# The opening of an encoder block on eight cores: row 0 of h in halves, another order of the first weights and of the first operands' low halves

## The chip, the cores and the metric

The kernel runs on the 8 cores of one Trainium2 chip, each for itself: every core computes 128 of the 1024 tokens and, so that its attention has the 512 tokens before its own, the first feed-forward layer of 640 tokens (T = 640, TT = 5 tiles of 128). The metric is device time in microseconds of the slowest core. A core has five engines with a queue each: PE (TensorE), DVE (VectorE), ACT (ScalarE), POOL (GpSimd) and SP (SyncE), which only issues DMAs here. They wait for each other by semaphores.

## The reference, cut to what matters

```python
mod = (silu(c) @ w_ada + b_ada).reshape(B, 3, 3, D_MODEL)      # shift, scale, gate of three sub-layers
h = rms_norm(x, g0) * (1 + scale0) + shift0                    # D_MODEL = 1024
g, u = split(h @ w_ffn1_in)                                    # 1024 x 5632
x = x + 0.5 * (1 + gate0) * ((silu(g) * u) @ w_ffn1_out)       # 2816 x 1024
# then the mixer (attention and short convolution), a second feed-forward layer, a final norm
```

All of it is float32. The kernel reaches that precision by splitting each operand of a matmul into a high part (what the reduced float32 format holds) and a low part (the rest), and by adding three products: high by high, low by high, high by low.

## The kernel before, in words

**Weights.** They come in chunks of 128 x 1024 (512 KB). A chunk is two blocks of 128 x 512. ACT casts a block to its high part (`split_hi`, L676), DVE subtracts that to get the low part (`split_lo`, L1001). There are 4 slots for raw chunks and rings of 10 blocks for the parts.

**The vectors of `mod`.** Each 128 of their 9216 entries come from 128 x 1024 of `w_ada`, one DMA, which DVE multiplies by the row silu(c) and sums (`ada_sum`, L1010). The first 16 (numbers 0 to 15) are scale and shift of the eight rows of h in the order K_ORDER; row i needs numbers 2i and 2i + 1. Six buffers hold `w_ada` tiles at first: two of its own, one in the last slot of the ring of high parts, one in that of low parts, two in the buffers of the weight sums. SP issues numbers 0 to 15, ACT the later ones (L755), each once the `ada_sum` that frees its buffer is done; from number 16 on two buffers are left. The table ADA_AT tells behind which block the later `ada_sum`s run.

**The opening.** x comes by tokens in five tiles. ACT squares and sums each (L683), POOL takes the power, DVE scales (L1039), PE transposes (L1553), DVE and ACT copy the result into h_f (L1044, L690). A row of h is 128 channels of 640 tokens: ACT multiplies it by the scale and adds the shift (L708), then casts its two halves of 320 tokens to high parts (L712), DVE makes the low parts (`first_low`, L1055) and counts `op_ready`, two for a row. PE then multiplies: a unit (i, j) is row i by a 128 x 128 tile for output j, 6 matmuls of 320 columns (`first_units`, L1562). Outputs 0 and 1 are gate and up of hidden tile G = 0, outputs 2 and 3 those of G = 1; there are 8 x 4 units. Between them PE transposes the identity a few times (`keep_warm`, L1539), a filler without a result. Once all rows are there (`hf_done` = 8), POOL (L587) and DVE (L1172) make sums and differences of rows, t1 to t4, which the seven-product scheme needs from hidden tile G = 4 on. ACT casts them (L816), DVE makes their low parts (L1176).

**The hidden tiles.** For G = 2 and 3 PE has 32 units of the same kind, and then the first down projection: 8 outputs m, 4 tiles each. A hidden tile is silu(gate) by ACT (L788), times up by DVE (L1132, it counts `hid_done`), cast by ACT (L779, high part), low part by POOL (L616) or, for the last of a group, by DVE (L1181, `hid_ready`). Four pairs of PSUM banks are all that there is: G = 2 uses those of G = 0, so PE waits for G = 0 to be multiplied (`hid_done` 1) before it begins G = 2. In the down projection PE does three of four tiles of outputs 0 and 1, waits for `hid_done` 4, does those of output 2, waits for `hid_ready` 4, and goes on. DVE adds each output to x (L1193), which until then has come by channels in four DMAs (L527). POOL makes the weight sums of the scheme from G = 4 on (L603).

## Time and profile before

| | |
|---|---|
| median of the 2 runs shown | 721.01 us (714.0 and 728.02) |
| time of the profiled execution | 712.4 us |
| span of its slowest core, first to last instruction | 710.6 us |
| spans of its eight cores | 705.8 to 710.6 us |
| PE busy | 676.7 us, 95% |
| DVE busy | 586.9 us, 83% |
| ACT busy | 333.5 us, 47% |
| POOL busy | 259.8 us, 37% |
| chain that ended last | PE 78%, DVE 11%, DMA 3%, issue 3%, ACT 3% |

The profile shows one execution, on its slowest core unless another is named. Times are counted from the first instruction of that core. The span leaves 1.8 us of the profiled execution's 712.4 us outside. Busy shares are means over stages: they say that PE carries the kernel, not where it waits. Matmuls overlap, so their distance is to be read from the starts, not from the durations.

### The profile page before, as it was taken

Reading aid. Unit: us, or ns where it says so; the run is one execution under the profiler, and the core shown is the slowest. Engines: PE = TensorE matmul, PEld = TensorE weight load, DVE = VectorE, ACT = ScalarE, POOL = GpSimd, SP = SyncE. Lnnn points to the kernel's source line nnn. Section 1 sums busy time; section 2 is a strip of 40 time slices with the busy share of each in tenths; the row PEclk is TensorE's granted clock in tenths of the full one; section 3 lists DMA queues with packets and bytes.
Section 4 is the critical chain, followed back from the end, with each engine's and each line's share of the span. In section 5 each row is a group of like instructions: output and inputs, shape, how many; then the busy total and the mean of one; then the engine's idle time right before and its main releaser. Section 6 shows DMA issues by size and latency. Waiting matters only on the chain.

```text
span 710.6 us, 10802 instructions; the slowest of 8 cores (705.8 to 710.6 us)
## 1 busy us (share of the span) xinstructions
PE 676.7 (95%) x4144; PEld 631.1 (89%) x4144; DVE 586.9 (83%) x771; ACT 333.5 (47%) x532; POOL 259.8 (37%) x165
## 2 busy tenths in 40 slices
PE   4699989999999999999999999999999988999995
PEld 4599979999999999999999999998888777787873
DVE  3998988999688989899878997678536798899986
ACT  4646422445213542245421444265525545988772
POOL 1006524572334524175133451441006643143342
PEclk9999999999999999999999999999999999999998
DMA  8989436235443454524544437239723549999980
GB/s 242 340 266 323 165 131 220 93 99 217 160 149 119 178 178 149 178 90 172 185 149 149 149 119 234 92 85 307 232 91 111 168 152 313 342 317 328 345 280 30
DMA packets 37923, 135.83 MB, mean 191 GB/s; under 512 B 4433, under 2 KB 4945, under 8 KB 37744
## 3 DMA queue, kind: packets, MB, share of 16 engines
q1 hardware_dynamic: 29520, 105.25, 44.9%
q10 hardware_dynamic: 8064, 29.36, 12.7%
q8 instruction: 33, 0.54, 0.3%
q0 software_dynamic: 288, 0.52, 0.3%
q14 instruction: 18, 0.15, 0.1%
HBM read 134.08 MB, written 0.52 MB: 189 GB/s over the span
## 4 chain that ended last, share of the span: by engine, by line
PE 78%; DVE 11%; DMA 3%; issue 3%; ACT 3%; POOL 1%; ACTq 0%; SPq 0%; POOLq 0%; DVEq 0%
PE pair L1467 74%; DVE w_lo L1001 4%; DVE ada L1010 1%; DMA x_tok<-xt 1%; DMA raw<-weights 1%; DVE ada_ring L1010 1%; PE pair L1782 1%; DVE op_lo L1176 1%; PE pair L1750 1%; DVE op_lo L1055 1%; ACT w_hi L676 1%; ACT h_f L708 1%; PE pair L1775 1%; DVE op_f L1172 1%; DMA ada_ring<-w_ada 1%
## 5 line engine op out<-in xcount | busy, mean ns | idle before, releaser
L1001 DVE TENSOR_TENSOR w_lo<-raw,w_hi 128x512 fp32r<-128x512 f32 (+1 forms) x200 | 233.7, 1186 | 44.8 <-ACT w_hi L676 44.0
L676 ACT CAST w_hi<-raw 128x512 fp32r<-128x512 f32 (+1 forms) x212 | 170.9, 818 | 143.9 <-PE pair L1467 117.1
L1467 PE MATMUL pair<-op_hi,w_hi 128*128 128x320 f32 x600 | 186.4, 311 | 2.3 <-DVE op_lo L1055 1.5
L1467 PE MATMUL pair<-op_hi,w_lo 128*128 128x320 f32 x600 | 185.9, 310 | 0.0
L1467 PE MATMUL pair<-op_lo,w_hi 128*128 128x320 f32 x600 | 185.9, 310 | 0.0
L1467 PEld LDWEIGHTS pair<-op_hi,w_hi 128*128 128x128 f32 x600 | 113.1, 189 | 3.3 <-DVE op_lo L1055 1.7
L1467 PEld LDWEIGHTS pair<-op_hi,w_lo 128*128 128x128 f32 x600 | 113.1, 188 | 0.0
L1467 PEld LDWEIGHTS pair<-op_lo,w_hi 128*128 128x128 f32 x600 | 113.1, 188 | 0.0
L1467 PE MATMUL pair<-hid_hi,w_hi 128*128 128x320 f32 (+2 forms) x352 | 109.3, 310 | 3.1 <-DVE sil L1132 1.7
L1467 PE MATMUL pair<-hid_hi,w_lo 128*128 128x320 f32 (+2 forms) x352 | 108.8, 309 | 0.0
L1467 PE MATMUL pair<-hid_lo,w_hi 128*128 128x320 f32 (+2 forms) x352 | 108.7, 309 | 0.0
L603 POOL TENSOR_TENSOR wsum<-raw 128x512 f32<-128x512 f32 x36 | 62.7, 1742 | 104.7 <-DVE w_lo L1001 88.8
L1010 DVE CUSTOM_DVE_ANT_0 ada_ring<-ada_ring,s_row,sm 128x1024 f32<-128x1024 f32 x62 | 86.2, 1390 | 7.8 <-DMA ada_ring<-w_ada 7.8
L676 ACT CAST w_hi<-wsum 128x512 fp32r<-128x512 f32 x72 | 44.5, 621 | 93.6 <-PE pair L1467 78.7
L1467 PE MATMUL pair<-w_hi,h_hi 128*128 128x512 f32 x216 | 85.9, 398 | 1.2 <-DVE w_lo L1001 0.7
L1467 PE MATMUL pair<-w_hi,h_lo 128*128 128x512 f32 x216 | 84.3, 390 | 0.0
L1467 PE MATMUL pair<-w_lo,h_hi 128*128 128x512 f32 x216 | 84.1, 389 | 0.0
L1001 DVE TENSOR_TENSOR w_lo<-wsum,w_hi 128x512 fp32r<-128x512 f32 x72 | 75.6, 1057 | 0.0
L1467 PEld LDWEIGHTS pair<-hid_hi,w_hi 128*128 128x128 f32 x352 | 66.2, 188 | 3.8 <-DVE sil L1132 1.9
L1467 PEld LDWEIGHTS pair<-hid_lo,w_hi 128*128 128x128 f32 x352 | 66.2, 188 | 0.0
L1467 PEld LDWEIGHTS pair<-hid_hi,w_lo 128*128 128x128 f32 x352 | 66.2, 188 | 0.0
L616 POOL TENSOR_TENSOR hid_lo<-sil,hid_hi 128x640 fp32r<-128x640 f32 x17 | 31.8, 1870 | 85.9 <-ACT hid_hi L779 85.9
(189 smaller groups left out, 913.4 us busy)
## 6 DMA issues: line engine op xcount, KB each, us to landing
raw<-weights SPq DMA_DIRECT2D x164, 512.0 KB, 7.1
ada_ring<-w_ada ACTq DMA_DIRECT2D x56, 512.0 KB, 4.4
ada<-w_ada SPq DMA_DIRECT2D x10, 512.0 KB, 8.4
ada_ring<-w_ada SPq DMA_DIRECT2D x6, 512.0 KB, 9.0
x_tok<-xt SPq DMA_DIRECT2D x5, 512.0 KB, 9.8
x<-xw SPq DMA_DIRECT2D x4, 640.0 KB, 12.7
bias<-bias_rows SPq DMA_DIRECT2D x8, 320.0 KB, 7.4
row<-rows SPq DMA_DIRECT2D x1, 1536.0 KB, 13.6
```

The lines of the kernel that those rows point to most:

```text
L603: nc.gpsimd.tensor_tensor(dst, x0, x1, f).then_inc(wsum_done, 1)
L616: nc.gpsimd.tensor_tensor(hid_lo[g][:], sil[G % 2][:], hid_hi[g][:].bitcast(F32), ALU.subtract).then_inc(hid_ready, 1)
L676: nc.scalar.copy(block_part(w_hi, n, 0, width(n)), source(n)).then_inc(hi_done, 1)
L708: nc.scalar.activation(row, row, ACT.Identity, bias=mcol(0, SHIFT, k), scale=mcol(0, SCALE, k))\
L1001: nc.vector.tensor_tensor(lo, source(n), hi.bitcast(F32), ALU.subtract).then_inc(lo_dve, 1)
L1010: nc.vector.tensor_tensor_reduce(out=w, in0=w, in1=s_row[:], scale=factor, scalar=sm[:, SM_BADA + f:SM_BADA + f + 1], op0=ALU.mult, op1=AL ...
L1055: nc.vector.tensor_tensor(lo, hf(K_ORDER[i], e), hi.bitcast(F32), ALU.subtract).then_inc(op_ready, 1)
L1172: nc.vector.tensor_tensor(dst, a, c, ALU.subtract).then_inc(t_dve, 1)
L1176: nc.vector.tensor_tensor(op(op_lo, name, 0, OPW), op(op_f, name, 0, OPW), op(op_hi, name, 0, OPW).bitcast(F32), ALU.subtract).then_inc(t_ ...
L1467: mm = nc.tensor.matmul(dst, a, b, start=first and i == 0, stop=read_between or (last and i == 2), skip_group_check=read_between)
L1750: return nc.tensor.matmul(pair[score_pair(h)][:, e * BANK:e * BANK + HALF], q_t[r, h // 2 * P:(h // 2 + 1) * P], k_sb[r, a:a + HALF], star ...
L1775: mm = nc.tensor.transpose(pair[P_PAIR][:, t * P:(t + 1) * P], s_buf[h % 2][:, t * P:(t + 1) * P], ident[:])
```

## The change: what it does

- SP issues the second weight chunk behind the first, ahead of the third tile of `w_ada`, and the fourth chunk ahead of tile 6 without a wait. The four DMAs of x by channels stand behind chunk number 7 instead of number 5.
- Row 0 of h is multiplied and cast by ACT in halves of 320 tokens. PE may begin its first half when that is split.
- The first four blocks are split in the order 0, 2, 1, 3, and PE does unit (0, 1) ahead of the fillers, right behind (0, 0).
- Blocks 8 and 9 are split ahead of the last row of h.
- The `ada_sum`s 16 and 17 move from hidden tile G = 2 to right behind the last row of h; SP issues their DMAs, ACT those from number 18 on, the first of them ahead of the silu of G = 0, the second right behind it.
- Of the four low parts of t2, t3, t1, t4, the last two move from behind G = 2 to behind the first group's last hidden tile, and to behind output 2 of the first down projection.

```diff
+OPENING = (0, 2, 1, 3)
...
 ADA += [mod_col(0, GATE, k) for k in range(KD)]
...
-
-
-ADA_AT = [UNIT[2] + 2, UNIT[2] + 3] + [UNIT[3] + i for i in (0, 1, 2)]
+ADA_EARLY = ADA_START + 2
+
+
+ADA_AT = [UNIT[2] + 2, UNIT[2] + 3, UNIT[3]]
...
-ADA_AT = dict(zip(ADA_AT, range(ADA_START, len(ADA))))
-assert len(ADA_AT) == len(ADA) - ADA_START
+ADA_AT = dict(zip(ADA_AT, range(ADA_EARLY, len(ADA))))
+assert len(ADA_AT) == len(ADA) - ADA_EARLY
...
+        def turn_of(n):
+
+            return OPENING[n] if n < len(OPENING) else n
+
         def hi_of(n):
 
-            return hi_done, n + 1
+            return hi_done, turn_of(n) + 1
 
         def lo_of(n):
 
             d = sum(m in POOL_LOW for m in range(n + 1))
-            return (lo_pool, d) if n in POOL_LOW else (lo_dve, n + 1 - d)
+            return (lo_pool, d) if n in POOL_LOW else (lo_dve, turn_of(n) + 1 - d)
...
-            for t in range(ADA_SLOTS):
+            load_ada(0)
+            load_ada(1)
+            load_chunk(0)
+            load_chunk(1)
+            for t in range(2, ADA_SLOTS):
                 load_ada(t)
                 if t % 2:
-                    load_chunk(t // 2)
+                    load_chunk(t // 2 + 1)
             for t in range(ADA_SLOTS, ADA_START):
                 load_ada(t)
-                if t == ADA_SLOTS + 1:
-                    load_chunk(3)
             for c in range(4, FC + PIECES - MX):
-                if c == 6:
+                if c in (5, 6):
+                    t = ADA_START + c - 5
+                    sp.wait_ge(*ada_of(range(t % ADA_RING, ADA_START, ADA_SLOTS)[-1]))
+                    w, (loaded_sem, _) = ada_slot(t)
+                    sp.dma_start(w, w_ada[ADA[t]]).then_inc(loaded_sem, 16)
+                if c == 8:
                     sp.wait_ge(tok_mm, 2 * TT)
                     for i in range(X_PARTS):
                         a = slice(i * KD * T // X_PARTS, (i + 1) * KD * T // X_PARTS)
...
                 if i == 0:
                     act.wait_ge(rows_dve, TT)
+                    act.wait_ge(*mod_of(0, SCALE, k))
+                    act.wait_ge(*mod_of(0, SHIFT, k))
+                    for e in range(2):
+                        nc.scalar.activation(hf(k, e), hf(k, e), ACT.Identity, bias=mcol(0, SHIFT, k),
+                                             scale=mcol(0, SCALE, k)).then_inc(half_row if e == 0 else hf_done, 1)
+                        act.wait_ge(half_row if e == 0 else hf_done, 1)
+                        nc.scalar.copy(h_operand(k, e)[0], hf(k, e)).then_inc(op_hi_done, 1)
+                    return
                 act.wait_ge(*mod_of(0, SCALE, k))
                 act.wait_ge(*mod_of(0, SHIFT, k))
                 nc.scalar.activation(row, row, ACT.Identity, bias=mcol(0, SHIFT, k), scale=mcol(0, SCALE, k))\
...
+            token_square(4)
             token_rows(2)
-            token_square(4)
             token_rows(3)
+            token_rows(4)
             split_hi(0)
+            first_row(0)
+            split_hi(2)
             split_hi(1)
-            token_rows(4)
-            for i in range(KD):
-                if 1 <= i <= 3:
-                    split_hi(2 * i)
-                    split_hi(2 * i + 1)
+            split_hi(3)
+            first_row(1)
+            split_hi(4)
+            split_hi(5)
+            first_row(2)
+            split_hi(6)
+            split_hi(7)
+            for i in range(3, KD - 1):
                 first_row(i)
+            act.wait_ge(*ada_of(ADA_START - 2))
             split_hi(8)
             split_hi(9)
+            first_row(KD - 1)
...
-            load_ada(ADA_START)
-            load_ada(ADA_START + 1)
+            load_ada(ADA_EARLY)
...
+                        if G == 0:
+                            load_ada(ADA_EARLY + 1)
...
+            def low_t(i):
+
+                name = ("t2", "t3", "t1", "t4")[i]
+                dve.wait_ge(t_hi_done, i + 1)
+                nc.vector.tensor_tensor(op(op_lo, name, 0, OPW), op(op_f, name, 0, OPW), op(op_hi, name, 0, OPW).bitcast(F32),
+                                        ALU.subtract).then_inc(t_ready, 1)
...
-            split_lo(1)
             first_low(0)
+            split_lo(2)
             ada_sum(2)
             ada_sum(3)
-            for i in range(1, KD):
-                if i < 4:
-                    split_lo(2 * i)
-                    split_lo(2 * i + 1)
-                if i < KD - 1:
-                    ada_sum(2 * i + 2)
+            split_lo(1)
+            split_lo(3)
+            first_low(1)
+            split_lo(4)
+            ada_sum(4)
+            ada_sum(5)
+            split_lo(5)
+            ada_sum(6)
+            first_low(2)
+            ada_sum(7)
+            split_lo(6)
+            split_lo(7)
+            for i in range(3, KD - 1):
+                ada_sum(2 * i + 2)
                 first_low(i)
-                if i < KD - 1:
-                    ada_sum(2 * i + 3)
+                ada_sum(2 * i + 3)
+            dve.wait_ge(*ada_of(ADA_START - 1))
             split_lo(8)
             split_lo(9)
+            first_low(KD - 1)
+            ada_sum(ADA_START)
+            ada_sum(ADA_START + 1)
...
                     if G == 2:
-                        for i, name in enumerate(("t2", "t3", "t1", "t4")):
-                            dve.wait_ge(t_hi_done, i + 1)
-                            nc.vector.tensor_tensor(op(op_lo, name, 0, OPW), op(op_f, name, 0, OPW),
-                                                    op(op_hi, name, 0, OPW).bitcast(F32), ALU.subtract).then_inc(t_ready, 1)
+                        low_t(0)
+                        low_t(1)
...
+                if p == 0:
+                    low_t(2)
                 for m in range(KD):
...
                         later_ada(n)
+                    if p == 0 and m == 2:
+                        low_t(3)
...
-            def plain_unit(n, j, k):
+            def plain_unit(n, j, k, opening=False):
 
                 w = [part(t, n + k // KH, k % KH * P, P) for t in (w_hi, w_lo)]
                 for e in range(2):
+                    if opening and e:
+                        pe.wait_ge(op_ready, 2)
                     hi, lo = h_operand(k, e)
                     mm = product(half_bank(j, e), *w, hi, lo, k == 0, k == KD - 1)
                 return mm
...
-                pe.wait_ge(op_ready, 2 * i + 2)
+                pe.wait_ge(op_ready, 2 * i + (1 if i + j == 0 else 2))
                 if i < 2:
                     pe.wait_ge(*lo_of(2 * j + i))
-                mm = plain_unit(2 * j, j, K_ORDER[i])
+                mm = plain_unit(2 * j, j, K_ORDER[i], i + j == 0)
                 if i == KD - 1:
                     mm.then_inc(chunk_done, 2)
 
-            for i, j in ((0, 0), (1, 0), (0, 1), (1, 1), (2, 0), (2, 1), (0, 2), (1, 2), (2, 2), (3, 0), (3, 1), (3, 2),
-                         (0, 3), (1, 3), (2, 3), (3, 3)):
+            for i, j in ((0, 0), (0, 1), (1, 0), (1, 1), (0, 2), (1, 2), (2, 0), (2, 1), (2, 2), (0, 3), (1, 3), (2, 3),
+                         (3, 0), (3, 1), (3, 2), (3, 3)):
                 first_units(i, j)
-                if i + j == 0:
+                if (i, j) == (0, 1):
                     keep_warm(*ada_of(2), 5)
                     keep_warm(*ada_of(3), 5)
                     keep_warm(hf_done, 2, 5)
```

Two places show how instructions move; the names are those of the sections above (`sil_73` is the silu of G = 0, `ISA ada_ring` an `ada_sum`, `ISA mod` its read of the sum).

DVE before, from the last row of h to hidden tile G = 1:

```order
L1055 TENSOR_TENSOR op_lo<-h_f,op_hi 128x320 [waits op_hi_done] x2
L1001 TENSOR_TENSOR w_lo<-raw,w_hi 128x512 [waits hi_done] x2
L1132 TENSOR_TENSOR sil_73<-pair,sil_73 128x640 [waits silu_done,chunk_done]
L1001 TENSOR_TENSOR w_lo<-raw,w_hi 128x512 [waits hi_done] x4
L1132 TENSOR_TENSOR sil_74<-pair,sil_74 128x640 [waits silu_done,chunk_done]
```

DVE in the change, the same place:

```order
L1032 TENSOR_TENSOR w_lo<-raw,w_hi 128x512 [waits hi_done,ada_done]
L1032 TENSOR_TENSOR w_lo<-raw,w_hi 128x512 [waits hi_done]
L1093 TENSOR_TENSOR op_lo<-h_f,op_hi 128x320 [waits op_hi_done] x2
L1041 ISA ada_ring,mod<-ada_ring,s_row,sm 128x1024 [waits ada_in0]
L1041 ISA mod 128x1
L1041 ISA ada_ring,mod<-ada_ring,s_row,sm 128x1024 [waits ada_in1]
L1041 ISA mod 128x1
L1181 TENSOR_TENSOR sil_73<-pair,sil_73 128x640 [waits silu_done,chunk_done]
L1032 TENSOR_TENSOR w_lo<-raw,w_hi 128x512 [waits hi_done] x4
```

The two block splits went ahead of the last row, and two `ada_sum`s now stand between it and the product of G = 0.

DVE before, from hidden tile G = 2's last `ada_sum` to the low part that ends the group:

```order
L1010 ISA ada_ring,mod<-ada_ring,s_row,sm 128x1024 [waits ada_in1]
L1010 ISA mod 128x1
L1176 TENSOR_TENSOR op_lo<-op_f,op_hi 128x1280 [waits t_hi_done] x4
L1001 TENSOR_TENSOR w_lo<-raw,w_hi 128x512 [waits hi_done]
L1010 ISA ada_ring,mod<-ada_ring,s_row,sm 128x1024 [waits ada_in0]
L1010 ISA mod 128x1
L1001 TENSOR_TENSOR w_lo<-raw,w_hi 128x512 [waits hi_done]
L1010 ISA ada_ring,mod<-ada_ring,s_row,sm 128x1024 [waits ada_in1]
L1010 ISA mod 128x1
L1132 TENSOR_TENSOR sil_74<-pair,sil_74 128x640 [waits silu_done,chunk_done]
```

DVE in the change, the same place:

```order
L1041 ISA ada_ring,mod<-ada_ring,s_row,sm 128x1024 [waits ada_in1]
L1041 ISA mod 128x1
L1054 TENSOR_TENSOR op_lo<-op_f,op_hi 128x1280 [waits t_hi_done] x2
L1032 TENSOR_TENSOR w_lo<-raw,w_hi 128x512 [waits hi_done]
L1041 ISA ada_ring,mod<-ada_ring,s_row,sm 128x1024 [waits ada_in0]
L1041 ISA mod 128x1
L1032 TENSOR_TENSOR w_lo<-raw,w_hi 128x512 [waits hi_done]
L1181 TENSOR_TENSOR sil_74<-pair,sil_74 128x640 [waits silu_done,chunk_done]
```

Ahead of the product of G = 3 (`sil_74`) two low parts of t and one `ada_sum` are gone; behind that product one more `ada_sum` is gone.

## Rows read from the trace of the kernel before

**Rows 1.** Cores: span and mean granted clock.

```profile
core 2: 710.6 us, clock 0.990
core 6: 710.6 us, clock 0.993
```

**Rows 2.** Waits of PE, 90 to 102 us, core 6.

```profile
PE pair L1467 <- DVE sil L1132: 1.7, 1, 1.7
PE pair L1467 <- DVE hid_lo L1181: 1.4, 1, 1.4
```

**Rows 3.** The same of core 2: total, times, longest.

```profile
PE pair L1467 <- DVE hid_lo L1181: 1.1, 1, 1.1
PE pair L1467 <- DVE sil L1132: 0.9, 1, 0.9
```

**Rows 4.** Timeline of PE, core 6: start, length, operation, idle before.

```profile
31.79 0.41 PE L1467 MATMUL pair<-op_hi,w_hi 128*128 128x320 f32 x1 [1.50 <-DVE op_lo L1055]
...
36.27 0.41 PE L1467 MATMUL pair<-op_hi,w_hi 128*128 128x320 f32 x1
...
57.58 0.31 PE L1467 MATMUL pair<-op_hi,w_hi 128*128 128x320 f32 x1
...
61.09 0.31 PE L1467 MATMUL pair<-op_hi,w_hi 128*128 128x320 f32 x1
...
100.66 0.41 PE L1467 MATMUL pair<-hid_hi,w_hi 128*128 128x320 f32 x1 [1.38 <-DVE hid_lo L1181]
```

**Rows 5.** Stretches of core 6: busy time by engine, granted clock, DMA.

```profile
32.00:36.00 4.00, 4.00 (x18) 3.96 (x17) 4.00 (x8) 2.78 (x5) 0.00 (x0) 0.57 0.99 349
...
90.00:100.00 10.00, 7.60 (x51) 7.07 (x49) 8.95 (x13) 1.86 (x3) 2.02 (x1) 1.00 0.43 152
```

**Rows 6.** Timeline of DVE in the opening, core 6.

```profile
25.09 0.49 DVE L1055 TENSOR_TENSOR op_lo<-h_f,op_hi 128x320 fp32r<-128x320 f32 x1 [0.35 <-ACT op_hi L712]
...
25.90 1.34 DVE L1010 CUSTOM_DVE_ANT_0 ada<-ada,s_row,sm 128x1024 f32<-128x1024 f32 x1
...
28.38 1.28 DVE L1001 TENSOR_TENSOR w_lo<-raw,w_hi 128x512 fp32r<-128x512 f32 x2
...
54.68 1.87 DVE L1055 TENSOR_TENSOR op_lo<-h_f,op_hi 128x320 fp32r<-128x320 f32 x2 [1.85 <-ACT op_hi L712]
56.47 2.64 DVE L1001 TENSOR_TENSOR w_lo<-raw,w_hi 128x512 fp32r<-128x512 f32 x2
60.05 0.82 DVE L1132 TENSOR_TENSOR sil<-pair,sil 128x640 f32<-128x640 f32 x1 [0.93 <-ACT sil L788]
```

**Rows 7.** Timeline of ACT in the opening, core 6.

```profile
23.65 0.92 ACT L708 ACTIVATE h_f<-h_f,mod 128x640 f32<-128x640 f32 x1 [1.41 <-DVE mod L1010]
```

**Rows 8.** Timeline of POOL, 50 to 65 us, core 6.

```profile
54.23 0.89 POOL L587 TENSOR_TENSOR op_f<-h_f 128x320 f32<-128x320 f32 x1 [34.55 <-ACT h_f L708]
...
61.73 1.21 POOL L587 TENSOR_TENSOR op_f<-h_f,op_f 128x320 f32<-128x320 f32 x1
```

**Rows 9.** Timeline of DVE, 104 to 112 us, core 6.

```profile
105.84 1.28 DVE L1010 CUSTOM_DVE_ANT_0 ada_ring<-ada_ring,s_row,sm 128x1024 f32<-128x1024 f32 x1
...
108.76 2.31 DVE L1010 CUSTOM_DVE_ANT_0 ada_ring<-ada_ring,s_row,sm 128x1024 f32<-128x1024 f32 x1
```

**Rows 10.** Timeline of POOL, the same stretch.

```profile
106.09 2.19 POOL L603 TENSOR_TENSOR wsum<-raw 128x512 f32<-128x512 f32 x1 [14.07 <-DVE w_lo L1001]
108.43 1.56 POOL L603 TENSOR_TENSOR wsum<-wsum,raw 128x512 f32<-128x512 f32 x1
```

**Rows 11.** Timeline of DVE, 81 to 124 us, core 6.

```profile
81.17 9.70 DVE L1176 TENSOR_TENSOR op_lo<-op_f,op_hi 128x1280 fp32r<-128x1280 f32 x4 [0.58 <-ACT op_hi L816]
...
101.85 0.88 DVE L1193 SCALAR_TENSOR_TENSOR x<-pair,mod,x 128x640 f32<-128x640 f32 x1 [1.24 <-PE pair L1467]
...
123.68 1.28 DVE L1010 CUSTOM_DVE_ANT_0 ada_ring<-ada_ring,s_row,sm 128x1024 f32<-128x1024 f32 x1 [2.79 <-DMA ada_ring<-w_ada]
```

**Rows 12.** DMA issue at 42.3 us: size, time to landing.

```profile
raw<-weights SPq DMA_DIRECT2D x1, 512.0 KB, 7.4
```

More of the change, by code:

```diff
@@ L306, in build @@
         tok_in = [sem(f"tok_in{t}") for t in range(TT)]
+        half_row = sem("half_row")
         x_in = sem("x_in")
@@ L757, in next_ada @@
             def next_ada(n):
-                if n in ADA_AT and ADA_AT[n] > ADA_START:
+                if n in ADA_AT and ADA_AT[n] > ADA_EARLY:
                     load_ada(ADA_AT[n] + 1)
```

## The prediction

> **What bounds the kernel now.** I read the list of cores first: cores 2 and 6 tie at a span of 710.6 us [rows 1], and the metric is the slowest core, so a gain counts as the worse of these two has it. Then the chain of the page: 78% PE. Then PE's waits. From 100.66 us on, PE runs without a gap for several hundred microseconds, so what the change can give or take must show in the time at which that run begins [rows 4]. Ahead of it two waits of PE stand in the first down projection: 1.7 us for the product of hidden tile G = 3 and 1.4 for its low part on core 6 [rows 2], 0.9 and 1.1 on core 2 [rows 3]. Both are DVE being late. Before them PE works from 36.27 to 94.7 us at one pace: from the second row of units to the first matmul of G = 2, 61.09, there are 28 units, (61.09 - 36.27) / 28 = 0.886 us each [rows 4]. That pace is my measure of PE at the full clock. The last 4 units begin at 57.58, while row 7 was split by 54.68 + 1.87 = 56.55 [rows 4, 6]: DVE is 1.0 us ahead there, no more.
>
> **The opening, term by term (core 6).** Prices: an `ada_sum` with its read 1.24 us (two in 25.90 to 28.38), a pair of block splits 1.28, a pair of row halves about 0.85 (25.09 to 25.90 and a tail) [rows 6]. ACT needs 0.92 for a row's scale and shift and about 0.36 to 0.5 a cast [rows 7]. The half-row scale and shift stands in no row: at least 0.36, the distance of casts of that width, at most the 0.92 of a whole row; I take 0.5, as the width halves.
> - Row 0 in halves. Its first half is split by about 25.2 instead of 25.6, its second by 26.0 as before, since ACT does the same casts one after the other. PE still has the filler behind `hf_done` 1 to do. Gain at PE: 0 to 0.4, and not on the path, as row 1 gates what follows.
> - The order 0, 2, 1, 3. DVE does one split (0.6) ahead of `ada_sum` 2 and 3 and two behind them. Row 1 is ready at about 31.6 (before: 31.7), with unit (0, 1) already done. Row 2 now has two more `ada_sum`s ahead of it and is ready at about 37.4, where PE's row-2 unit began at 36.27 before [rows 4]. By then PE has done 6 units instead of 4. From 37.4, 26 units x 0.886 = 23.0 end at 60.4.
> - DVE carries the same work and runs about 1.1 us later than before: rows 3 to 6 are ready at about 41.9, 45.5, 49.1 and 52.7, PE needs each at or after that. Row 7: `ada_sum` 15 ends at 53.9, scale and shift 54.9, first cast 55.4, then the two halves. They took 1.87 instead of 0.85, since POOL had begun its sums at 54.23 [rows 6, 8]; POOL will begin 1 us after scale and shift again. Row 7 is ready at 57.3, and 4 x 0.886 puts the end of the opening at 60.85. Before: 61.09. Gain 0.25; bounds 0 and 0.7 (row 7 unslowed).
> - Chunk 1 and chunk 3 come earlier, tiles 2 to 7 of `w_ada` about 1.6 us later. DVE takes none of them within a microsecond of that. Cost 0.
> - Blocks 8 and 9 ahead of row 7 need chunk 4 landed by about 52. SP issues it behind tile 15 of `w_ada`, which waits for `ada_sum` 9 (43.1 by the count above), so at about 43.3; landing took 7.4 [rows 12]: 50.7. Cost 0. These two splits took 2.64 beside POOL [rows 6] and now take 1.28 ahead of it.
>
> **The new wait.** Behind row 7 DVE now has `ada_sum` 16 and 17, and the product of G = 0 stands behind both. PE needs that product to begin G = 2, since their PSUM banks are the same. Before, the product ran 60.05 to 60.87, just ahead of 61.09 [rows 4, 6]. Now DVE begins `ada_sum` 16 at 57.2. POOL is in its eight sums, 54.23 to 62.9 before [rows 8], about 0.7 later now. What an `ada_sum` costs beside POOL is the term that decides. Where POOL's instruction was already running, it took 2.31 us (108.76, POOL since 108.43); where it began first, 1.28, and POOL's took longer (105.84 and 106.09) [rows 9, 10]. Here POOL is always in one of its sums, so I take 2.0 to 2.31 for each: DVE is free at 61.7, the product ends at 62.5, PE begins G = 2 at 62.65. Unslowed: 57.2 + 2.5 = 59.7, silu of G = 0 (ACT, about 0.9 behind PE's last unit of it at 59.1) 59.9, product done 60.75, no wait. So the term is a wait of **1.8 us** at G = 2, bounds 0 and 1.9. With the opening's gain, G = 2 begins 1.55 later than before.
>
> The Trainium skill, GPSIMD Engine Reference, section Specifications, says that GpSimd's SBUF interfaces are shared with VectorE and that instructions of VectorE with two SBUF inputs contend there. An `ada_sum` has two. By that rule alone both would be slowed whoever began first, 4.6 us for the two; by the rows of 105.84 it is the order of starting that counts, and the two could cost 2.5. [rows 9] has one of each, so the trace bears the rule out only where POOL began first.
>
> **The moved low parts.** Ahead of the product of G = 3 DVE loses two low parts of t, 9.70 / 4 = 2.42 each [rows 11], and two `ada_sum`s of G = 2 and 3, 2.5 together: 7.3 us. Against this it arrives at G = 2 up to 2 us later. PE had done G = 3 by 61.09 + 32 x 0.886 = 89.4 [rows 4], wanted the product 6 tiles (5.3 us) later, at 94.7, and waited 1.7 [rows 2]: DVE delivered it 7 us after the end of G = 3. Now PE ends G = 3 at 91.0, and DVE reaches the product at 91.0 to 92.2; it is wanted at 96.3. The low part that ends the group is ready by 95, wanted 9 tiles (7.9 us) after G = 3, at 98.9. **Both waits go**: 3.06 us on core 6, 2.0 on core 2.
> The third low part of t then runs while DVE would wait for PE's first output (it waited 1.24 there), the fourth behind output 2; later in that projection DVE sat idle for 2.79 [rows 11]. PE needs them only at G = 4, 28 us later. Cost 0; if their cover were gone, 2.4 each on DVE, still behind a ring of ten blocks.
> x by channels: issued about 52 instead of 43, 2.6 MB, some 13 us to land, so by 66; DVE wants it at 98. Cost 0, and chunks 6 and 7 no longer stand behind it.
>
> **Sum.** Core 6: +1.55 - 3.06 = -1.5. Core 2: +1.55 - 2.0 = -0.5. The worse counts: span 710.6 - 0.5 = 710.1, and with the 1.8 outside 711.9, against 712.4 of the profiled execution. That execution is 8.6 below the median shown and 1.6 below the lower of the two runs. I give **712.5 us**, between 711.9 and 714.0 - 0.5 = 713.5.
>
> **The rivals.**
> 1. The two `ada_sum`s aren't slowed (they win the port each time). No new wait; core 2 gains 0.25 + 2.0 = 2.3: 710.1. For it: 105.84 [rows 9]. Against: the block splits of the same stretch took 2.64 / 2 = 1.32 instead of 0.64 each [rows 6].
> 2. Slower: the clock falls behind the new wait. PE stood idle for 1.50 at 31.79, and the stretch 32 to 36 was granted 0.57, the 1.2 GHz level for most of it [rows 4, 5]; there it was hidden, as row 2 was late anyway. Behind the start of G = 2 nothing hides it. A mean of 0.57 over 4 us is (1 - 0.57) / 0.5 x 4 = 3.4 us at the lower level, and half of that is lost: 1.7. 712.4 - 0.5 + 1.7 = 713.6, and 715.2 with the lower run's offset. It decides from 0.5 us of loss on. Against it: the wait of 1.7 in the down projection, behind long work as this one is, left the clock at 1.00 from 90 to 100 us [rows 2, 5]. The Trainium skill, TensorE: Matmul & The Clock Gate, section What's actually happening, says that the gate halves the clock behind idleness and that activity releases it; by that rule 713.6 is the time, and the trace has one case for it and one against.
> 3. The waits at the first down projection stay in part, since DVE enters G = 2 late (ACT waits for `ada_sum` 16 and 17 ahead of its casts of blocks 10 and 11, and so moves the chain after it). Half of core 2's 2.0 remains: 712.9. For it: DVE has no idle time from 60 to 95 to catch up in. Against: the margins of 4 us above.
> 4. The change doesn't do what it says: row 0 in halves brings nothing because the filler and row 1 gate PE. I hold this likely and have it in the sum, at 0.25.
>
> **How the numbers follow.** Forecast 0.55, rival 1 0.2, rival 2 0.12, rival 3 0.13. All lie between 710 and 715, within 1% of each other. A measurement of this kernel can tell about 2% from no change, 14 us. The range of the cases on the profiled execution's footing is 709.5 to 713.6, the lower run's footing adds 1.6. The two runs shown lie 14 apart, so that a median can stand 7 above its lower run, 720; below, 708 takes in rival 1 with row 7 unslowed and a slowest core that fares like core 6. Range 708 to 720. Faster by over 2% would be under 706.6 and needs twice what any case gives: 0.03. Slower by over 2%, over 735: 0.02. Within: 0.95.
>
> **What would show it.** PE's first matmul of G = 2 with about 1.8 us idle before it, released by DVE's product of G = 0 (right), or none (rival 1). Two `ada_sum`s of 2.0 to 2.3 us each in front of that product. The start of row 2's units near 37.4, the last row's low halves near 55.4. No wait of PE between 91 and 100 us, and the down projection's `hid_ready` step some 1.5 us earlier on core 6. The granted clock behind G = 2's start at 1.00 (or near 0.5: rival 2). The prediction is wrong if chunk 4 lands behind 53 us, since ACT then holds up row 7, or if the gapless run ends on another wait that only its present lateness hides.

## The result, and the profile after

The changed kernel takes 716.07 us (median of 13 runs, 713.55 to 745.39), the kernel before, on the same chip, 712.98 (12 runs). The ratio is 1.0038 [1.0025, 1.0051]; two later groups gave 1.0037 [1.0025, 1.0050] each. So it is **slower by 2.7 us**: within the 2%, but clear of no change, and on the other side of the small gain that was forecast (0.5 us of span). The time itself lies inside the range of 708 to 720. Ratios leave out the executions in which a die or the whole chip was granted a clearly lower clock; for the four kernels of experiment 7 that was every execution of a first group, so their ratios come from a second group on another chip.

The profiled execution took 716.43 us. Its cores, and PE's share on the slowest (core 4), against [rows 1]:

```profile
core 2: 713.4 us, clock 0.989
core 4: 714.6 us, clock 0.988
core 7: 706.1 us, clock 0.993
```

```profile
PE 679.4 (95%) x4144; PEld 634.6 (89%) x4144; DVE 583.4 (82%) x771; ACT 333.7 (47%) x533; POOL 259.0 (36%) x165
```

The spread has grown: 705.8 to 710.6 us before, 706.1 to 714.6 now. What PE waits for on core 4, ahead of G = 2, in the first down projection and in G = 4 (total us, times, longest), to be read beside [rows 2, 3]:

```profile
PE pair L1518 <- DVE sil L1181: 0.6, 1, 0.6
...
PE pair L1518 <- DVE sil L1181: 2.7, 1, 2.7
...
PE pair L1518 <- issue: 1.9, 1, 1.9
```

The first is the new wait at G = 2, for the product of G = 0: 0.6 where 1.8 stood in the sum. The second is the old wait for the product of G = 3, which was to go and is longer. The third had no counterpart in the run of PE without gaps from 100.66 us on [rows 4]. It stands ahead of the sixth of the seven products of G = 4 and ends at 133.56. The view calls it "issue", but PE's instruction waits for the second sum of DVE there, `ub<-pair,u`, and that one ended at 132.98 + 0.48 = 133.46 (the last row of the DVE timeline further down).

Behind the second and the third wait stands something else. PE of core 4 by stretches (us, busy time and instructions, granted clock, DMA share, GB/s):

```profile
92.00:94.00 2.00, 2.00 (x15) 1.00 0.00 0
94.00:96.00 2.00, 0.15 (x2) 1.00 0.00 0
96.00:100.00 4.00, 3.12 (x12) 0.53 0.41 131
100.00:104.00 4.00, 4.00 (x19) 0.61 0.00 0
...
133.00:137.00 4.00, 3.44 (x14) 0.60 0.02 4
```

A granted clock of 0.5 is the 1.2 GHz level. Here it lasts about 3.4 us at a time, sometimes twice in a row, and each time takes 1.7 us (3.4 x 0.5) by the rows; I call that a drop. Its price is seen in PE's starts, behind the wait and ahead of it:

```profile
93.55 0.31 PE L1518 MATMUL pair<-hid_hi,w_hi 128*128 128x320 f32 x1
93.69 0.31 PE L1518 MATMUL pair<-hid_lo,w_hi 128*128 128x320 f32 x1
93.84 0.31 PE L1518 MATMUL pair<-hid_hi,w_lo 128*128 128x320 f32 x1
96.88 0.63 PE L1518 MATMUL pair<-hid_hi,w_hi 128*128 128x320 f32 x1 [2.73 <-DVE sil L1181]
97.31 0.47 PE L1518 MATMUL pair<-hid_lo,w_hi 128*128 128x320 f32 x1
97.58 0.47 PE L1518 MATMUL pair<-hid_hi,w_lo 128*128 128x320 f32 x1
```

Starts are 0.147 us apart ahead of it and 0.267 behind it.

**All cores.** The table gives PE's waits (gaps of over 0.15 us ahead of a matmul, those ahead of fillers in the opening left out, us, mean of the eight cores) and the clock lost between 86 and 150 us (1 - granted clock, summed over stretches of 1 us).

| kernel | 25 to 50 us | 50 to 75 | 88 to 105 | 120 to 136 | clock lost | mean span |
|---|---|---|---|---|---|---|
| before | 2.67 | 0.07 | 1.91 | 0 | 0 | 708.7 |
| changed | 2.46 | 0.81 | 1.65 | 2.02 | 1.49 | 710.7 |

G = 2 begins at 59.8 us in the mean, 59.5 before. That difference says little, since cores start unevenly: the time from a core's first instruction to the end of its second `ada_sum`, ahead of the first row of h, is 19.8 to 23.5 us over the cores of the two executions, and 0.8 us shorter in the mean in this one. On core 6, the second `ada_sum` before and now, and the start of G = 2 now (before: 61.09 [rows 4]):

```profile
22.25 1.27 DVE L1010 CUSTOM_DVE_ANT_0 ada_ring<-ada_ring,s_row,sm 128x1024 f32<-128x1024 f32 x1
```

```profile
19.94 1.28 DVE L1041 CUSTOM_DVE_ANT_0 ada_ring<-ada_ring,s_row,sm 128x1024 f32<-128x1024 f32 x1
...
60.05 0.41 PE L1518 MATMUL pair<-op_hi,w_hi 128*128 128x320 f32 x1 [0.59 <-DVE sil L1181]
```

Counted from the end of that `ada_sum`, G = 2 begins after 38.8 us on all eight cores of the changed kernel, and after 37.6 to 38.3 (mean 37.8) before. So the opening with its new wait costs 1.0 us. The span, counted from there too, grows from 687.0 to 689.8 in the mean; 1.7 of these 2.8 us lie behind the start of G = 2. They are made up of 1.8 more of waits in the two later columns, about 1.0 for the lower clock (an estimate: 1.49 by the rows, at the price of a drop that experiment 8 finds), and 1.0 less of waits behind 140 us (7.3 before, 6.3 now), for which no run gives the reason.

**Where the waits come from.** Chunk 8, the first behind x by channels. DMA issues of core 4 in 52 to 56 us (times, KB each, median us to landing), and ACT, which casts that chunk (start, duration, idle before):

```profile
x<-xw SPq DMA_DIRECT2D x2, 640.0 KB, 16.8
raw<-weights SPq DMA_DIRECT2D x1, 512.0 KB, 18.8
```

```profile
63.43 1.13 ACT L690 CAST w_hi<-raw 128x512 fp32r<-128x512 f32 x2
72.70 1.14 ACT L690 CAST w_hi<-raw 128x512 fp32r<-128x512 f32 x2 [8.14 <-DMA raw<-weights]
```

The chunk was issued at 53.9 and cast at 72.7. On core 6 it was issued at 53.5 and cast at 71.1; before, issued at 59.2, it had landed by 68.1. The casts of core 6, before and now:

```profile
68.12 1.14 ACT L676 CAST w_hi<-raw 128x512 fp32r<-128x512 f32 x2 [2.75 <-DMA raw<-weights]
```

```profile
71.12 1.14 ACT L690 CAST w_hi<-raw 128x512 fp32r<-128x512 f32 x2 [6.96 <-DMA raw<-weights]
```

A chunk issued 5.7 us earlier comes 3 us later, with 2.6 MB of x ahead of it. In the kernel before it was chunk 6 that stood behind x; it took 15 to 16 us to land, issued at 43 to 47, and DVE stood still for at most 0.8 us. Now DVE stands still for 2.8 to 5.0 us, and is late for the product of G = 3, on core 4 with a sum slowed beside POOL on the way:

```profile
67.08 1.28 DVE L1032 TENSOR_TENSOR w_lo<-raw,w_hi 128x512 fp32r<-128x512 f32 x2
73.35 1.29 DVE L1032 TENSOR_TENSOR w_lo<-raw,w_hi 128x512 fp32r<-128x512 f32 x2 [4.99 <-ACT w_hi L690]
...
92.10 2.32 DVE L1041 CUSTOM_DVE_ANT_0 ada_ring<-ada_ring,s_row,sm 128x1024 f32<-128x1024 f32 x1
...
94.35 1.74 DVE L1032 TENSOR_TENSOR w_lo<-raw,w_hi 128x512 fp32r<-128x512 f32 x1
96.01 0.81 DVE L1181 TENSOR_TENSOR sil<-pair,sil 128x640 f32<-128x640 f32 x1
...
112.65 2.58 DVE L1054 TENSOR_TENSOR op_lo<-op_f,op_hi 128x1280 fp32r<-128x1280 f32 x1
...
127.78 1.28 DVE L1041 CUSTOM_DVE_ANT_0 ada_ring<-ada_ring,s_row,sm 128x1024 f32<-128x1024 f32 x1 [2.36 <-DMA ada_ring<-w_ada]
...
132.98 0.48 DVE L1174 TENSOR_TENSOR ub<-pair,u 128x320 f32<-128x320 f32 x1
```

The lower rows are the second place. The fourth low part of t takes 2.58 us from 112.65 on; the sums behind it free the two buffers of `w_ada` that much later, ACT issues the next loads later, and DVE waits 2.36 for the last of them all the same. It reaches G = 4 after PE.

The idle time and the wait go together core by core. On all 24 cores of three executions of the changed kernel, PE's wait for the product of G = 3 is DVE's idle time ahead of chunk 8 less 2.2 or 2.3 us: 2.75 and 0.53 on core 7 of this one, 4.99 and 2.73 on core 4, 6.23 and 3.96 on core 6 of another.

### The profile page after: what moved, and what is told of

Same layout as the page of the kernel before. It is cut to its first block, busy times and chain, and to the rows that moved or that the text cites. A ratio compares the mean times of both kernels' runs of the same rounds, so it can differ in the third digit from the quotient of the medians.

```text
span 714.6 us, 10805 instructions; the slowest of 8 cores (706.1 to 714.6 us)
## 1 busy us (share of the span) xinstructions
PE 679.4 (95%) x4144; PEld 634.6 (89%) x4144; DVE 583.4 (82%) x771; ACT 333.7 (47%) x533; POOL 259.0 (36%) x165
## 4 chain that ended last, share of the span: by engine, by line
PE 78%; DVE 11%; DMA 4%; issue 3%; ACT 3%; POOL 1%; ACTq 0%; POOLq 0%; SPq 0%
PE pair L1518 74%; DVE w_lo L1032 4%; DMA raw<-weights 3%; DVE ada_ring L1041 1%; DVE ada L1041 1%; DMA x_tok<-xt 1%; PE pair L1835 1%; ACT w_hi L690 1%; PE pair L1803 1%; DVE op_lo L1054 1%; DVE op_f L1221 1%; DVE op_lo L1093 1%; ACT h_f L730 1%; PE pair L1828 1%; PE pair L1913 0%
## 5 line engine op out<-in xcount | busy, mean ns | idle before, releaser
L1041 DVE CUSTOM_DVE_ANT_0 ada_ring<-ada_ring,s_row,sm 128x1024 f32<-128x1024 f32 x62 | 88.6, 1430 | 6.8 <-DMA ada_ring<-w_ada 6.8
L1032 DVE TENSOR_TENSOR w_lo<-wsum,w_hi 128x512 fp32r<-128x512 f32 x72 | 70.3, 983 | 0.7 <-ACT w_hi L690 0.6
```

What stands on the lines that cost most here:

```text
L1032: nc.vector.tensor_tensor(lo, source(n), hi.bitcast(F32), ALU.subtract).then_inc(lo_dve, 1)
L1041: nc.vector.tensor_tensor_reduce(out=w, in0=w, in1=s_row[:], scale=factor, scalar=sm[:, SM_BADA + f:SM_BADA + f + 1], op0=ALU.mult, op1=AL ...
```

## The experiments

Ratios are to the kernel before on the same chip. The groups ran on different chips, on three of which most cores were granted about 0.967 in the mean with either kernel, so spans are compared within a group and waits across groups. The waits and the clock are those of one execution of each kernel. Waits and clock are counted as in the table above.

| kernel | 50 to 75 | 88 to 105 | 120 to 136 | clock lost | ratio |
|---|---|---|---|---|---|
| changed, again | 0.95 | 2.44 | 1.82 | 1.28 | 1.0037 [1.0025, 1.0050] |
| x behind chunk 9 | 0.82 | 0.87 | 1.27 | 0.21 | 1.0006 [0.9988, 1.0024] |
| fourth low part early | 0.95 | 2.10 | 0.48 | 0.86 | 1.0016 [0.9999, 1.0033] |
| both | 0.68 | 0.85 | 0.20 | 0.21 | 0.9987 [0.9972, 1.0002] |
| x behind chunk 13 | 0.81 | 0 | 3.22 | 1.92 | 1.0001 [0.9991, 1.0012] |
| x behind 13, fourth early | 0.68 | 0 | 0.47 | 0 | 0.9960 [0.9947, 0.9973] |
| same, sums 16 and 17 behind | 0.49 | 0 | 0.77 | 0 | 0.9961 [0.9948, 0.9974] |
| x behind 13, low parts at G = 2 | 0.95 | 0.70 | 0.35 | 0 | 0.9991 [0.9981, 1.0000] |
| opening alone | 7.48 | 0 | 0 | 4.05 (60 to 76 us) | 1.0078 [1.0066, 1.0091] |
| before + low parts moved | 0.27 | 0.03 | 2.76 | 1.1 (cores 0 to 5) | 1.0008 [0.9992, 1.0024] |
| before + x behind chunk 7 | 0.54 | 2.19 | 0.14 | 0.43 | 1.0006 [0.9996, 1.0016] |
| before + x behind 13, low parts early | 0 | 1.25 | 0.90 | 0.21 | 1.0000 [0.9986, 1.0015] |
| changed, filler in the waits | 0.68 | filled | 0.83 beside the fillers | 0 | 1.0020 [1.0010, 1.0029] |

Theory A: the chunk behind x by channels lands late and makes DVE late for the product of G = 3. Theory B: the fourth low part of t pushes the loads and sums behind it and so G = 4. The rivals: the new opening itself; the clock.

**1. x by channels two chunks later** (the changed kernel otherwise).

```diff
-                if c == 8:
+                if c == 10:
                     sp.wait_ge(tok_mm, 2 * TT)
```

> The change, with the four DMAs of x by channels behind chunk 9 instead of chunk 7. Theory A (chunk 8 is late because 2.6 MB of x stand before it on SP's queue; DVE idles 4 to 5 us for it and brings the product of G = 3 late): chunk 8 is cast before 65 us instead of at 71 to 73, DVE's idle time of 3.8 to 5.0 us before it goes, PE's wait of 1.1 to 2.7 us for the product of G = 3 goes; the later wait of 1.7 to 3.3 us in hidden tile G = 4 stays. Ratio to the kernel before 1.001, against 1.0038 of the change. Rival (DVE is late by its own work, slowed beside POOL, and would be so without the late chunk): the wait for the product of G = 3 stays above 1 us, ratio 1.003 to 1.004.

The wait at G = 3's product went on cores 3, 5 and 6, fell to 0.2 on core 0 and stayed at 1.5 to 1.8 us on the other four. Core 4, ACT, and the issues of 64 to 67 us:

```profile
79.08 1.14 ACT L690 CAST w_hi<-raw 128x512 fp32r<-128x512 f32 x2 [10.01 <-DMA raw<-weights]
```

```profile
raw<-weights SPq DMA_DIRECT2D x1, 512.0 KB, 12.9
```

Chunk 8 was cast by 65 us, as A has it. The chunk that now stands behind x, number 10, took 12.9 us; on core 5, where it was cast at 76.56, there was no wait. DVE stood idle for it for 3.6 to 3.9 us on the four cores that kept the wait, for 1.3 to 2.4 on the others. It is the same mechanism, one place down; the expectation, that the wait would go, did not allow for it.

**2. The fourth low part behind the third.**

```diff
                 if p == 0:
                     low_t(2)
+                    low_t(3)
...
-                    if p == 0 and m == 2:
-                        low_t(3)
```

> The change, with the fourth low part of t right behind the third, ahead of the down projection's loop, instead of behind output 2. Theory B (the 2.5 us of that low part fall where DVE's idle time is no cover, since the DMAs of w_ada that it waits for are issued only behind its own earlier sums; so it reaches G = 4 late): PE's wait of 0.8 to 3.3 us in hidden tile G = 4, about 36 us behind the start of the down projection, goes or falls under 0.3; ratio 1.000 to 1.001. The wait for the product of G = 3 stays. Rival (that wait comes from the two-buffer ring of w_ada and the weight sums of POOL alone, whatever the low part does): it stays above 1.5 us on most cores, ratio 1.0035 to 1.004.

**3. Both of these.**

> The change, with both edits: x by channels behind chunk 9, and the fourth low part right behind the third. If A and B hold and add: no PE wait over 0.5 us between 62 and 140 us; ratio 0.998 (the change's 1.0038 less about 2.0 and 2.3 us of 713). If the DVE's own load bounds it, one wait takes the place of the other and the ratio stays above 1.001.

With the fourth low part early (experiment 2) the wait at G = 4 went on five cores and shrank to 0.7 to 1.8 on the rest, that at G = 3 stayed, as B has it. With both, cores 0, 2, 5 and 7 had none behind 62 us; the others kept 1.3 to 2.1 at G = 3's product, where the expectation had nothing over 0.5. By the ratio alone the second edit is not clear of the change (its interval reaches 1.0033, the change's begins at 1.0025), the two together are; which wait went is read from the waits.

**4. The kernel before with only the low parts moved** (its `low_t` as in the change, fourth behind output 2).

> The kernel before, with nothing but the low parts moved: the first two behind G = 2, the third behind the first group's last hidden tile, the fourth behind output 2 of the down projection. Theory B: both waits of the down projection on PE (0.9 to 1.7 and 0.4 to 1.4 us) go, a wait of 1.5 to 3 us appears in hidden tile G = 4; ratio 0.999 to 1.002. The forecast on record would have had it at 0.997, with no new wait.

Both waits of the down projection go (0.24 on one core is left), and PE waits 1.9 to 3.5 at G = 4 on every core, on core 7:

```profile
PE pair L1476 <- issue: 3.5, 1, 3.5
```

What the moved low parts give they give back some 30 us later, and the ratio is 1.0008. B is shown without anything else of the change.

**5. The changed kernel again, and x behind chunk 13**, alone and with the fourth low part early (`if c == 14`).

> The changed kernel itself, as the yardstick of this group. It was measured at 1.0038 [1.0025, 1.0051] of the kernel before. If that is what it costs on any chip, the ratio here is 1.003 to 1.005; if the 2.7 us belonged to one chip's DMA speed, it is nearer 1.001.

> x by channels behind chunk 13 instead of chunk 7 (it is then issued at about 75 us). Theory A (whatever chunk stands behind the 2.6 MB of x lands late: chunk 8 in the changed kernel, chunk 10 with x behind chunk 9, where a wait of 1.5 to 1.8 us stayed on four cores) expects no PE wait at 93 to 97 us on any core, and 0.998 to 1.000 of the kernel before. The rival (that wait comes from the sums of 1.3 to 2.3 us beside GpSimd and the low parts on VectorE, not from chunk 10) expects 1.5 us to stay on about four cores and the ratio of x behind chunk 9, 1.0006. The wait at i=5 of G=4 (0.4 to 2 us, fourth low part of t) stays in both.

> x behind chunk 13, and the fourth low part of t right behind the third. Theories A and B together (A: chunk behind x; B: the fourth low part pushes the up-projection's last sums of G=4) expect no PE wait of over 0.6 us between 62 and 140 us on any core, and 0.996 to 0.998 of the kernel before. Rival: moving the fourth low part up lets a wait come back at G=3's product or at the first residual of the down projection, 0.999 to 1.000.

With x behind chunk 13 no core waits at G = 3's product: A holds, and the rival to it falls. But the wait at G = 4 grew from 1.8 to 3.2 us in the mean: PE comes there earlier and DVE doesn't, so 1.4 of the 2.4 us gained at the first place are lost at the second. DVE of core 4 there, without and with the fourth low part moved:

```profile
123.81 1.28 DVE L1041 CUSTOM_DVE_ANT_0 ada_ring<-ada_ring,s_row,sm 128x1024 f32<-128x1024 f32 x1 [4.55 <-DMA ada_ring<-w_ada]
```

```profile
118.69 1.28 DVE L1041 CUSTOM_DVE_ANT_0 ada_ring<-ada_ring,s_row,sm 128x1024 f32<-128x1024 f32 x1 [2.99 <-DMA ada_ring<-w_ada]
```

The same sum starts 5.1 us earlier. ACT issues the load it waits for at 111.4 instead of 114.8, which is 3.4 us; 1.2 of them this execution was ahead anyway (the first `ada_sum` of the projection began at 98.07 instead of 99.24), so that 2.2 are the 2.57 us of work moved. The other 1.8 are the load itself, which took 7.2 instead of 9.0 us. With both mended four cores still wait 0.6 to 1.0 at G = 4, where the expectation had nothing over 0.6; no drop of the clock is left from 86 to 150 us, and the kernel is **2.9 us faster than the kernel before**.

**6. The opening alone**: x ahead of chunk 6, all four low parts at G = 2.

> The opening's new order and row halves alone: x by channels ahead of chunk 6 and all four low parts of t at G=2, as in the kernel before. If the opening is worth the 0.65 of PE waits that its own rows show less (3.07 before, 2.46 to 3.5 after, with the wait at the product of G=0), the ratio is 0.999 to 1.001. If the two adaLN sums ahead of the product of G=0 and the slots that they take from the DMA queue cost more than the opening gives, 1.002 or over, with waits of 2 us or more at 60 to 66 us or at 95 us.

PE waits 4.3 to 8.9 us at G = 2. DVE of core 7:

```profile
56.72 1.89 DVE L1041 CUSTOM_DVE_ANT_0 ada_ring<-ada_ring,s_row,sm 128x1024 f32<-128x1024 f32 x1
...
67.47 1.28 DVE L1041 CUSTOM_DVE_ANT_0 ada_ring<-ada_ring,s_row,sm 128x1024 f32<-128x1024 f32 x1 [8.86 <-DMA ada_ring<-w_ada]
...
68.68 0.82 DVE L1181 TENSOR_TENSOR sil<-pair,sil 128x640 f32<-128x640 f32 x1
```

Tile 17 of `w_ada` stood behind x and took 16.0 us (13.4 to 16.4 over the cores), and the product of G = 0 stands behind its sum. So with this opening x had to move; the place it was moved to is what costs.

**7. Parts of it apart.** x behind chunk 7 in the kernel before:

> The kernel before with x by channels behind chunk 7 instead of ahead of chunk 6, nothing else. On the slowed chip its waits at 93 to 99 us were 1.6 to 3.3 on cores 0 to 3 (1.0 to 2.7 with x ahead of chunk 6). If x costs only what it delays of a chunk that is soon needed: 1.000 to 1.001 here. If x behind chunk 7 is bad in itself, 1.002 to 1.004.

Its ratio is 1.0006 [0.9996, 1.0016], no cost clear of noise, though PE waits 0.5 us more at G = 2 and 0.3 more in the down projection. Chunk 8 is issued at 56 to 57 us there, some 14 us behind the first part of x, and takes 4.6 to 8.4 us. The place behind chunk 7 is bad only together with an opening that issues chunk 8 at 52 to 54 us, about 4 us behind x.

The old opening with both parts mended:

> The kernel before, opening included, with only the two mended parts: x behind chunk 13 and the low parts of t moved, the fourth right behind the third. With the new opening the same two gave 0.9960 [0.9947, 0.9973]. If the new opening is worth 0.2 to 0.6 us, 0.9965 to 0.997; if it costs as much as it gives, 0.996; if it costs more, 0.995 or less. On the slowed chip cores 0 to 3 of this kernel had no wait or up to 1.4 us at 94 and 128 us.

The changed kernel, both mended, sums 16 and 17 behind the product of G = 0:

```diff
             first_low(KD - 1)
-            ada_sum(ADA_START)
-            ada_sum(ADA_START + 1)
...
                                     .then_inc(hid_done, 1)
+                                if G == 0:
+                                    ada_sum(ADA_START)
+                                    ada_sum(ADA_START + 1)
```

> The changed kernel with x behind chunk 13, the fourth low part behind the third, and adaLN sums 16 and 17 behind the product of G=0. The wait of 0.59 at 59 to 62 us goes (on the slowed chip it was gone, and none came in its place before 125 us): 0.9952 against 0.9960 with them ahead. Rival: slack at 88 to 90 us had covered it anyway on the core that ends last, 0.9960.

x behind chunk 13, all four low parts at G = 2:

> The changed kernel with x behind chunk 13 and all four low parts of t at G=2, as in the kernel before. On the slowed chip cores 0 to 3 waited 0.67 to 0.73 at 94 us, nothing at hid_lo, and 0 to 0.95 at 127 us. From that: 1 us over the kernel with two of them moved ahead of the first residual (0.9960), so 0.997 to 0.998. If the low parts' move is what takes away the waits, 0.999 or over.

The second of these four is what I had not expected: the old opening makes 1.0000 of the two mended parts, the new one 0.9960 (0.9961 on this very chip, with the sums behind). The new opening is thus worth about 2.8 us once x is out of its way, though G = 2 begins later with it (0.4 us with the sums behind, 1.0 with them ahead, from the second `ada_sum`). The two later waits explain some 2 us of this (2.8 to 3.7 us on cores 5 to 7 of the one, at most 1.6 on any core of the other); the rest is open. DVE of core 7 of the old opening shows where they come from. It has three sums ahead of G = 3's low part, each waiting for its load (the last behind the product), where the new opening with the sums behind has one, at 88.28:

```profile
85.99 1.51 DVE L1010 CUSTOM_DVE_ANT_0 ada_ring<-ada_ring,s_row,sm 128x1024 f32<-128x1024 f32 x1 [2.11 <-DMA ada_ring<-w_ada]
...
90.47 1.28 DVE L1010 CUSTOM_DVE_ANT_0 ada_ring<-ada_ring,s_row,sm 128x1024 f32<-128x1024 f32 x1 [2.35 <-DMA ada_ring<-w_ada]
...
93.98 1.29 DVE L1010 CUSTOM_DVE_ANT_0 ada_ring<-ada_ring,s_row,sm 128x1024 f32<-128x1024 f32 x1 [0.88 <-DMA ada_ring<-w_ada]
```

With sums 16 and 17 behind the product the wait of 0.59 at G = 2 is gone (the 0.49 left in the table is the one for row 7) and the ratio is the same, as the rival of that run has it. Against the last run's 0.9991, the low parts' move (the fourth early) is worth 0.003, 2.1 us; 0.7 of it is the wait that stays at G = 3's product, and the waits do not account for the rest.

**8. The clock.** Fillers on PE inside both waits, the changed kernel otherwise, and the changed kernel beside it:

```diff
+            def fill(j, count):
+
+                for _ in range(count):
+                    nc.tensor.transpose(pair[j][:, HALF:HALF + P], ident[:], ident[:])
...
+                            if G == PLAIN and i == 5:
+                                pe.wait_ge(comb_done, 1)
+                                fill(3, 8)
+                                for m in FREED[b + 1]:
+                                    pe.wait_ge(*lo_of(m))
+                                fill(3, 4)
...
                 if ahead > 2:
+                    pe.wait_ge(silu_done, up)
+                    fill(2, 6)
+                    pe.wait_ge(*ada_of(ADA_AT[UNIT[3]]))
+                    fill(2, 4)
+                    pe.wait_ge(*lo_of(FREED[UNIT[3] + 1][-1]))
+                    fill(2, 4)
                     pe.wait_ge(hid_done, up)
```

> The changed kernel itself, as the yardstick beside the filler: 1.0037 of the kernel before, as in two groups so far. Granted clock at its lower level behind a part of the waits of 1.8 us and more at 94 to 98 and 127 to 134 us, 1.7 us lost by the rows each time.

> The changed kernel with fillers on PE (transposes of the identity into a pair of banks that is free then) inside the wait for the product of G=3 (6 on arrival, 4 behind the sum, 4 behind the block split ahead of the product) and inside the one at i=5 of G=4 (8 and 4). The waits for DVE end when they did. If the lower clock behind the waits carries part of the loss (per core one to three stretches of 3.4 us, each some 1.0 to 1.5 us longer by the spacing of matmuls), no stretch of lower clock stands at 94 to 104 and 127 to 138 us and the ratio falls from 1.0037 to 1.001 to 1.0025. If the waits alone carry it (what is lost behind them is caught up, as DVE is the bound there), 1.003 to 1.004; a filler that ends behind the wait costs 0.3 us at most, 0.0004.

The changed kernel beside it gave 1.0037 [1.0025, 1.0050] once more. With the fillers no core shows a granted clock under 0.95 from 86 to 150 us, and the ratio falls to 1.0020. PE of core 4 at the first place:

```profile
93.52 0.31 PE L1518 MATMUL pair<-hid_hi,w_lo 128*128 128x320 f32 x1
93.67 1.69 PE L1597 MATMUL pair<-ident 128*128 128x128 f32 x14
95.18 0.41 PE L1518 MATMUL pair<-hid_hi,w_hi 128*128 128x320 f32 x1
95.43 0.31 PE L1518 MATMUL pair<-hid_lo,w_hi 128*128 128x320 f32 x1
95.58 0.31 PE L1518 MATMUL pair<-hid_hi,w_lo 128*128 128x320 f32 x1
```

The starts stay 0.15 apart. DVE is earlier by 0.3 us at most in the mean of the cores, so the 0.0017, **about 1.2 of the 2.7 us, is put down to the lower clock behind the waits**. That the clock held is shown; the size is less certain. The two intervals meet, and averaged over all cores instead of the slowest the span fell by only 0.1 us on the cores granted about 0.967 and by 0.8 on the others. The spans of the changed kernel give a like price for one drop: over the 16 cores of its first two executions, span less the time of the first down-projection matmul less the two waits is 618.2 us in the mean where the clock held (7 cores) and 619.4 behind one drop (6 cores). Core 4 of the first had 4.7 us of waits and three drops, core 2 5.0 us and one drop; the drops make core 4 the slowest.

## Why the prediction was wrong, step by step

- **Gain of the opening, 0.25.** Wrong in sign: it loses about 0.45. G = 2 begins 1.0 later, counted from the second `ada_sum`, and 0.59 of that is the new wait. On the same footing row 7 was split 34.4 us behind that `ada_sum`, 33.0 before, where the forecast has 57.3 - 23.5 = 33.8; PE now waits 0.49 for it. Row 2, forecast for 37.4 on core 6, began at 35.6 only because the whole core ran 2.3 earlier. That row halves bring nothing was not tried apart. That the new opening is worth about 2.8 us further on was not in the working in this form: it has the two `ada_sum`s that leave the stretch ahead of 95 us as 2.5 us of DVE work only, not as waits for loads.
- **The new wait, 1.8.** Mis-sized: 0.59. POOL's sums were there, but the two `ada_sum`s took 1.89 each, not 2.0 to 2.31. The Trainium skill's rule on shared interfaces (GPSIMD Engine Reference, Specifications) was borne out in kind, since both `ada_sum`s were slowed; the price was 3.64 for the two, between the 4.6 that the forecast drew from that rule and the 2.5 of the rows where DVE began first. It did not matter in the end (experiment 7). With the lost 0.45, G = 2 was 1.0 late where the forecast had 1.55.
- **Both down-projection waits go.** Wrong. That for G = 3's low part went on every core; that for the product stayed at 0.5 to 2.7 (before: 0.9 to 1.7). The DVE work that left was counted too high for the product: the order of DVE's instructions has one `ada_sum` fewer ahead of it, not two, so 6.1 us and not 7.3. That alone would have left it in time: without idle time DVE had 2.2 us to spare, where the working has 4. What was not counted is that DVE would stand idle for 2.8 to 5.0 us ahead of chunk 8.
- **x by channels: cost 0, chunks 6 and 7 no longer stand behind it.** This is the first failed step. I followed x to its reader and not the chunk that had come to stand behind x, although it is issued 3.6 us after x's first part. Chunk 8 took 16.6 to 18.8 us to land, and the wait of 0.5 to 2.7 us at G = 3's product follows from it. Experiments 1 and 5 show it.
- **Fourth low part: cost 0.** The second failed step, and the larger one: a wait of 2.0 us in the mean at G = 4 that was not there before. I took the 2.79 us of DVE's wait for `w_ada` [rows 11] as cover. It isn't: the load is issued when a sum two before it is done, so that work put ahead of the sums moves the load along and the idle time stays behind it. And the ring of ten blocks was not what G = 4 waited for, but the DVE sum in the middle of it. Experiments 2 and 4 show it.
- **Rival 2, the clock.** It was the right mechanism with nearly the right price a drop (1.7 by the rows; about 1.2 of time) at another place, and the chance of 0.12 was too low. I argued from one wait of 1.7 us that left the clock at 1.00 [rows 2, 5]. In three executions of the changed kernel the two places have 48 waits; behind or within 15 of the 24 longer ones (1.8 to 4.0 us) the clock fell, behind none of the shorter. That is no border: in the opening of the kernel before a wait of 1.50 was followed by the lower clock [rows 4, 5]. The Trainium skill's page TensorE: Matmul & The Clock Gate (What's actually happening) says that idleness halves the clock; here the trace agrees, with 0.53 and 0.61 behind a wait of 2.73. Behind 9 of the 24 longer waits the clock stayed up.
- **Rival 3, waits stay in part since DVE is late**: the outcome was of this kind, but its cause was given as DVE entering G = 2 late, and 712.9 is too low by 3.
- **The sum.** +1.55 and -2.0 gave -0.5 on the slowest core. By the runs it is +1.0 up to the start of G = 2 and +1.7 behind it in the mean of the cores, and more on the slowest, which has the longest waits and the most drops. The first term came as near as 1.0 to its 1.55 by two errors against each other, and the time stays inside the stated range because that is 12 us wide; neither is to the credit of the working.

What stays open: which waits bring the lower clock; the row halves' own share; why the changed kernel waits 1.0 us less behind 140 us; and most of the gain of the best of these kernels. That one, x behind chunk 13 and the fourth low part early, ran at 0.9960 [0.9947, 0.9973], 2.9 us faster, while its waits at the two places are only 1.4 us shorter than before and its G = 2 begins 1.0 us later.

## What to carry to other kernels

When a large transfer is moved in a queue, price the first small one that comes to stand behind it, from its issue to its need, and not only the transfer itself. Idle time that ends on a load is cover only if the load is issued independently of the work put ahead of it; in a ring of two buffers it moves along. A wait of PE is worth its length and, once it is long, the clock behind it, so look at the granted clock behind each wait of the changed kernel, and count a mended stage as gained only when the next wait does not grow by as much. Cores start unevenly, so compare two executions from an early event that the change doesn't touch, not from the first instruction.

## What was not expected of the hardware

- A 512 KB load behind 2.6 MB of x took 16.6 to 18.8 us on the cores of the changed kernel and 10.8 to 12.9 in experiment 1, against 7.2 in the median of all 164 weight loads. On core 6 a lead of 5.7 us in issue became 3 us of delay.
- The lower clock came in pieces of about 3.4 us, one to three on a core in this stretch, or none behind waits as long. Of equal waits on two cores one was followed by it: 1.9 on core 3 of the first execution not, 1.95 on core 4 was. Fourteen fillers of together 1.7 us at the first place, and twelve at the second with gaps of up to 1.8 us left ahead of them, kept it away on all cores.
- An `ada_sum` on DVE took 1.89 in a row of POOL's 128x320 sums, between the 1.28 and the 2.31 of [rows 9].
